# Looked-up rows: their sums folded in later, their gathers paced by TensorE, their buffers moved

## The edit

Four things are changed:

1. `peer_schedule` puts no look behind each eleventh unit of v's part, so the last look stands behind unit 121 and not 110. A gather whose look stands behind unit n, n over 8, now also waits in POOL's order until PE has used unit n - 8.
2. `sums` gets a place of its own, floats 20480 to 22528, clear of the copies. The four splits that go to `Tail.more` now wait only for the 192 looks, not for PE's fold.
3. PE's fold goes from unit 122 to two places behind it: the first half of the columns directly before `turn_back(0)`, the second directly before `turn_back(1)`. The wait for all looks goes with the first half.
4. In layer 0 SP issues three more weights between the units, at 236, 242 and 248. `AHEAD` moves the splits of places 117, 119 and 121 to 122, 123 and 124. The seventh weight (`diff_q0`+2) is no longer split there at place 125, but later, in a call that stands in the code of the next stage already (`lo_to(q_first + 2)`, and `hi_to` on ACT).

```diff
-        n = min(2 * LISTS - q, 1)
+        n = min(2 * LISTS - q, 1 if k % 11 != 10 else 0)
...
+LOOK_UNIT = {q: k for k in range(128) for q in LOOKS_AT[k]}
+LEAD = 8
...
-            copies = sums = several(R, 2, UNIT)
+            copies = several(R, 2, UNIT)
...
+            sums = several(region(big, 128 * DENSE), 2, UNIT)
...
-        place(W.first["diff_k0"] + 3, Tail.more[0], looked(0, 2 * LISTS), plain_used(0, 256 - LATE + 1))
+        place(W.first["diff_k0"] + 3, Tail.more[0], looked(0, 2 * LISTS))
         for i in range(3):
-            place(W.first["diff_q0"] + i, Tail.more[1 + i], looked(0, 2 * LISTS), plain_used(0, 256 - LATE + 1))
+            place(W.first["diff_q0"] + i, Tail.more[1 + i], looked(0, 2 * LISTS))
...
-        AHEAD = [{96: n, 104: n + 1, 114: n + 2, 117: n + 3, 119: n + 4, 121: n + 5, 125: n + 6}]
+        AHEAD = [{96: n, 104: n + 1, 114: n + 2, 122: n + 3, 123: n + 4, 124: n + 5}]
...
-                        e.wait_ge(*looked(l, 2 * LISTS))
-                        e.wait_ge(s_fold, 16 * (l + 1))
-                        for f in range(2):
-                            e.wait_ge(*ys[f].before)
-                            for i in range(2):
-                                e.matmul(ys[f].view, Peer.fold[:, 128 * i:128 * i + 128],
-                                         Peer.sums[i][:, f * 512:(f + 1) * 512], start=i == 0, stop=False)
...
+                def looked_up(f):
+
+                    if f == 0:
+                        e.wait_ge(*looked(l, 2 * LISTS))
+                        e.wait_ge(s_fold, 16 * (l + 1))
+                    e.wait_ge(*ys[f].before)
+                    for i in range(2):
+                        e.matmul(ys[f].view, Peer.fold[:, 128 * i:128 * i + 128],
+                                 Peer.sums[i][:, f * 512:(f + 1) * 512], start=i == 0, stop=False)
+
                 for k in range(128 - LATE, 128):
                     blocks(k, 1).then_inc(s_pused, 1)
                     if k == 124:
+                        looked_up(0)
                         turn_back(0)
+                looked_up(1)
                 turn_back(1)
...
             def look_up(l, q):
+                if LOOK_UNIT.get(q, 0) > LEAD:
+                    e.wait_ge(*plain_used(l, 128 + LOOK_UNIT[q] - LEAD))
...
-                    if i in (215, 220, 225):
+                    if i in (215, 220, 225) or l == 0 and i in (236, 242, 248):
```

## The program it belongs to

```python
def block(xc):                                   # for each token
    ...                                          # 128 of 16384 experts are chosen: idx, gate
    u_e = jnp.take(u, idx, axis=0)
    v_e = jnp.take(v, idx, axis=0)
    act = jax.nn.gelu(jnp.einsum('ted,td->te', u_e, xc))
    return jnp.einsum('te,ted->td', gate * act, v_e)
```

## The kernel as it stood

| | us |
|---|---|
| Median of three runs | 2105.57 (2104.73 to 2107.37) |
| The profiled execution | 2105.74 |
| Its span, first to last instruction | 2104.0 |
| PE busy | 2017.1 (96%) |
| DVE, ACT, POOL busy | 1383.1, 601.8, 656.1 |

### One profiled run, no edit

One profiled execution on the slowest core, in us unless ns is written; L12 is line 12 of the kernel. 1 busy time (PEld: TensorE's weight loads), 2 busy tenths in 40 slices (PEclk: granted clock), 3 DMA queues, 4 the chain that ended last, 5 costly groups with the idle time before them and its releaser, 6 DMA issues.

```text
span 2104.0 us, 32828 instructions
## 1 busy us (share of the span) xinstructions
PE 2017.1 (96%) x13084; PEld 1849.3 (88%) x13084; DVE 1383.1 (66%) x2724; ACT 601.8 (29%) x1171; POOL 656.1 (31%) x619
## 2 busy tenths in 40 slices
PE   9999999999999998979999999999999899999999
PEld 9878899999999888967689999999988898777887
DVE  7567499777754545248839977775544627877885
ACT  3455411233200000026531123320000104765554
POOL 1000003889853333000100388975342310000000
PEclk9999999999999999989999999999999999999999
DMA  7546489999999999724458999999999983343565
GB/s 268 181 140 210 159 291 358 407 398 369 383 408 409 409 408 409 284 90 141 151 187 255 357 408 402 364 389 408 409 409 406 409 328 124 101 140 121 190 192 168
DMA packets 169271, 612.40 MB, mean 291 GB/s; under 512 B 19984, under 2 KB 20096, under 8 KB 168864
## 3 DMA queue, kind: packets, MB, share of 16 engines
q1 hardware_dynamic: 107712, 391.63, 51.2%
q0 software_dynamic: 59984, 217.28, 26.6%
q10 hardware_dynamic: 1424, 1.41, 0.2%
HBM read 606.89 MB, written 1.05 MB: 289 GB/s over the span
## 4 chain that ended last, share of the span: by engine, by line
PE 75%; DMA 17%; DVE 4%; issue 2%; ACT 1%; SPq 0%; POOL 0%; ACTq 0%; DVEq 0%; POOLq 0%
PE ps L996 27%; PE ps L1027 14%; DMA plain<-in_peer_v 9%; DMA plain_in_xs<-in_peer_v 7%; PE ps L700 5%; PE ps L736 4%; PE ps L739 4%; PE ps L743 4%; PE ps L783 3%; PE ps L703 3%; PE ps L983 2%; PE ps L772 2%; PE ps L835 1%; PE ps L683 1%; PE ps L686 1%
## 5 line engine op out<-in xcount | busy, mean ns | idle before, releaser
L1027 PE MATMUL ps<-big,plain 128*128 128x160 f32 x2752 | 405.2, 305 | 20.7 <-DMA plain<-in_peer_v 16.1
L1027 PEld LDWEIGHTS ps<-big,plain 128*128 128x128 f32 x2752 | 383.4, 192 | 41.7 <-issue 21.1
L2530 DVE SCALAR_TENSOR_TENSOR big<-big 128x1024 f32<-128x1024 f32 x166 | 213.2, 1284 | 227.0 <-DMA big<-in_peer_v,big 225.3
L996 PE MATMUL ps<-big,plain 128*128 128x160 f32 x2496 | 357.2, 302 | 3.8 <-DMA plain<-in_peer_u 3.8
L996 PEld LDWEIGHTS ps<-big,plain 128*128 128x128 f32 x2496 | 345.8, 192 | 3.9 <-issue 3.9
L2110 DVE TENSOR_TENSOR lo<-raw,hi 128x1024 fp32r<-128x1024 f32 (+1 forms) x195 | 236.1, 1219 | 106.9 <-ACT hi L1506 106.2
L3212 POOL DMA_INDIRECT big<-in_peer_v,big x168 | 165.8, 987 | 288.8 <-DVE big L2530 274.2
L1506 ACT ACTIVATE hi<-raw 128x1024 fp32r<-128x1024 f32 (+1 forms) x195 | 204.7, 1055 | 152.0 <-PE ps L743 51.9
L996 PE MATMUL ps<-big,plain_in_xs 128*128 128x160 f32 x1600 | 234.3, 305 | 7.0 <-issue 7.0
L996 PEld LDWEIGHTS ps<-big,plain_in_xs 128*128 128x128 f32 x1600 | 225.1, 194 | 8.0 <-issue 8.0
L1027 PE MATMUL ps<-big,plain_in_xs 128*128 128x160 f32 x1344 | 198.8, 306 | 12.2 <-DMA plain_in_xs<-in_peer_v 9.7
(11 more groups left out here) (411 smaller groups left out, 2612.3 us busy)
## 6 DMA issues: line engine op xcount, KB each, us to landing
plain<-in_peer_v SPq DMA_DIRECT2D x172, 512.0 KB
plain<-in_peer_u SPq DMA_DIRECT2D x156, 512.0 KB
plain_in_xs<-in_peer_u SPq DMA_DIRECT2D x100, 512.0 KB
plain_in_xs<-in_peer_v SPq DMA_DIRECT2D x84, 512.0 KB
raw<-in_ret_vg SPq DMA_DIRECT2D x32, 512.0 KB
raw<-in_peer_q SPq DMA_DIRECT2D x24, 512.0 KB
raw<-in_ffn_up SPq DMA_DIRECT2D x22, 512.0 KB
raw<-in_ffn_down SPq DMA_DIRECT2D x22, 512.0 KB
```

The lines of the kernel that those rows point to most:

```text
L996: ins = e.matmul(u.view[:, j * DENSE:(j + 1) * DENSE], w[:, k, :], Peer.xT[:, k, :], start=k == 0, stop=k == 7)
L1027: ins = e.matmul(us[b // 2].view[:, b % 2 * DENSE:(b % 2 + 1) * DENSE], w[:, b * 128:(b + 1) * 128], experts[:, k, :], start=k == 0 and b ...
L2530: e.scalar_tensor_tensor(out=sums, in0=rows, scalar=w, in1=sums, op0=ALU.mult, op1=ALU.add).then_inc(s_looked, 1)
```

## Timing with the edit

Change in run time: -0.66%.

| | before | after |
|---|---|---|
| Median, us | 2106.20 (2104.73 to 2111.79, 6 runs) | 2094.13 (2088.93 to 2096.34, 6 runs) |
| The profiled execution, us | 2105.74 | 2090.1 |
| Its span, us | 2104.0 | 2088.3 |

The ratio is 0.9934, with a 95% interval of 0.9921 to 0.9946: 12 us by the medians, 15.7 us by the two profiled spans. The forecast was 14.0 us.

A forecast was written before the change was run, and what follows sets the result against it. PE, busy 2017 of 2104 us, was taken as the bound, so gains come from its waits and slow clock. 6.6 + 3.0 + 1.4 + 3.0 = 14.0 us off 2105.74 gives 2091.7 us, range 2084 to 2100.

The forecast's parts named there:

- The stall, layer 0: At `turn_back(0)`, PE's wait for DVE's copies of the banks goes: 6.6 us.
- The slow clock behind it: Layer 0, `turn_back(0)` and three half-units behind it: 7.8 us become 4.8 at full clock, 3.0 us gained.
- The fold's cover of 0.68 us, both layers: Before `turn_back(1)`, the fold's second half fills PE's wait for the copies: 0.7 us a layer, 1.4 in all.
- Last look further along, less the early loads, layer 0: Last gather lands at unit 116.5, not 112: 4.0 us at 0.89 a unit, less 3.2 for three weights: 0.8.
- Last look further along, layer 1: Last gather lands at unit 116.5 instead of 114, at 0.89 us a unit: 2.2 us gained.
- third rival: Layer 0's stall is not cured, as the last look comes too late; about 4 us gained, 2101 us; 6%.
- the slow stretch behind the stage: From 913.6 to 922.9 us, clock 0.50 behind waits for DVE: stays, counted as nothing; 3 us kept for the range.
- The early loads: Three weights issued at 236, 242 and 248 in layer 0 take full-pipe time: 3.2 us lost.
- SP's hold: SP's load at 248 is held for about three units; costs nothing while under seven units.
- fourth rival: Slower: SP held at 236, 242 or 248 until PE's loads run out; 2111 us at nine units beyond seven; 5%.
- The pacing: In v's part, ten gathers to eleven units give PE a 2.45 us period, against 2.56, and gathers end later.
- second rival: Only the stall goes: gathers leave gaps, early loads cost full price, or slow clock stays; 2095 to 2102 us; 17%.

The follow-up runs named there:

- the kernel with the waits alone: Kernel before, with `sums` in its own place and the four splits not waiting for PE; 2095.05 us, ratio 0.9952.
- the order and the waits alone: Kernel before plus one look left out in eleven and gathers paced at n - 8, its four splits at 122 to 125; 2102.26 us, ratio 0.9985.
- late pacing: Changed kernel without its three early loads, gathers waiting for unit n - 3 only for looks behind units over 60; 2081.59 us, run again 2086.24 us.

## Review

### Why the prediction was right, and where it was not

The time lies in the range, 2.4 us over the forecast, and the sum is made of the right parts. That the sum came so near is in part luck: the two terms of the last look were 3.0 us too low together, and the stretches outside v's parts lost 1.8 us. Held against the two profiled executions:

| Term | predicted, us | measured, us |
|---|---|---|
| The stall, layer 0 | 6.6 | 6.6 |
| The slow clock behind it | 3.0 | 3.2 |
| The fold's cover of 0.68 us, both layers | 1.4 | 1.4 |
| Last look further along, less the early loads, layer 0 | 4.0 - 3.2 = 0.8 | 2.2 |
| Last look further along, layer 1 | 2.2 | 3.8 |
| All else | 0 | -1.8 |
| Sum | 14.0 | 15.4, of 15.7 in the spans |

*The stall* went as worked out, and the kernel with the waits alone shows that the split's wait on PE was its whole cause. The third rival had it uncured; 10.48 us of idle DVE before the copies decide against it.

*The slow clock* was the stall's. From the first turn to the second fold, 891.20 to 895.79, the same three groups take 4.6 us, where they took 7.8; where the stall stays (the order and the waits alone), the first transposes take 2.08 us again. Predicted as well, the slow stretch behind the stage stayed: 3.56 and 2.05 us of waits for DVE stand before it in every kernel.

*The fold's cover* is shown by its removal: 0.68 us of wait comes back twice.

*The early loads* were priced at 3.2 us for what they take from a full pipe; without them the time is 4.0 us shorter by the medians and 2.8 in the trace. What the prediction left open was whether the cure needed them. It didn't: the stall is gone without them. They bought margin alone, 10.48 us of idle DVE before the copies, where the kernel without them has none.

*SP's hold* at 248 was there, 4.7 us or two units, and cost nothing. The fourth rival asked for over 13 units.

*The pacing* is the step that failed in its mechanism. The prediction put the later end of the gathers down to POOL's waits: "its gather starts when PE has used unit 113". In layer 0 it starts at unit 113.7 with the waits and at 113.8 without them, and in the changed kernel too it is DVE for which POOL waits last (5.78 us). The order of the looks does it, through a split between them that waits for PE. The section on the kernel says that DVE has no wait on PE in its looks; that is true of the looks, and was no longer true of the queue in which they stand. I asked only what the new waits would do, not what the new order would. In layer 1 the gather does start at unit 113.0, by the waits; but the last look is at 116.6 without them too, between 114.9 to 115.7 in the kernels with the old order and 117.0 to 117.5 with the waits. So a good part of the move is the order's there as well, and how it comes about in layer 1 I did not follow up. Only with a lead of 3 do the waits set the end in both layers.

Nor did the shares follow the count of ten gathers to eleven units. It gave PE a period of 2.45 us in the full stretch; from 658 to 853 us it was 2.66 before, 2.60 in the changed kernel and 2.63 without the waits (1173, 1199 and 1188 records in 195 us). No term of the sum rests on it.

*Its size* was also low. I took 116.5 of a range from 115.5 to 119, because paced gathers "no longer stand six deep". In layer 0 they still do, behind that split. And the start of layer 1 was read a unit early: at 1704.88 us PE was at unit 114, but the last look ended at 1707.24, at 114.9. At unit 118, 6 units x 0.89 - 3.2 = 2.1 us in layer 0, which is what was measured (2.2), and 2.6 x 0.89 = 2.3 in layer 1. There 3.8 were measured in this execution, but 3.0 in the same kernel's next one, and 2.5 and 2.3 in the two without the early loads, which touch layer 0 alone. So 0.89 us a unit stands, with some 1 us of scatter in a layer.

What speaks for 0.89 most is that it priced the order and the waits alone (5.5 us in layer 0 for 6.2 units) and the late pacing: 4.0 and 4.9 units further are 7.9 us, and 7.6 were measured. It supposes a full pipe, and the second rival's "gaps" are what happened where that wasn't so, with a lead of 3 from the start.

The medians' 12.1 us are less than the spans' 15.7. The profiled execution is among the fastest of the six, and the part of the span outside v's two parts is not the same length from one execution to the next (below).

### What to carry to other kernels

A wait that stands in the middle of an engine's order holds all that is queued behind it, so moving work past it is a pacing by itself; list the waits that a reordered item is moved past before pricing the ones that are added. Where two streams share a full pipe, price a shift by how far the compute engine has come when the other stream ends, not by the sum of the waits, and put the hold where the pipe can't run dry. Take a change apart: here three weights loaded early cost about 3 us and cured nothing, and the kernel without them, paced late, is 23 us faster than the kernel before, nearly twice the gain of the change.

### What the runs showed of the hardware

- The pipe gives gathers and unit loads half each as long as both have work: a look every 2.56 us, 512 KB at half of 409 GB/s, in the full stretch of the kernel before. The Trainium skill (DMA: Bandwidth & Descriptors, Queues, rings and completion order) says that each DMA engine goes round the queues that have work, a packet at a time. The trace agrees with the equal halves. What a hold on the gathers does, the runs show: waits with a lead of 8 left the pipe at 408 GB/s and the time as it was without them (2092.77 and 2092.44 us), and with a lead of 3 from the start it fell to 330 GB/s for 20 us.
- One program's time scatters by 2 to 13 us within a kernel, and the profiled executions suggest where. Up to layer 0's v part they take 578.1 to 582.9 us, between the two v parts 501.3 to 507.2, and after layer 1's 361.0 to 361.1 in all fourteen. The first and the last of these stretches hold the same code in all kernels; the middle one also holds the seventh weight's split where the fourth part of the change is in. So a single profile prices a stage, but not a kernel. The two longest sums (1451.1 and 1449.8 us, others 1440.5 to 1447.8) are both of the kernel with late pacing. The first stretch is at its longest there too (582.9 and 582.7 us), and nothing of the pacing comes before its end, so part of the length is not the pacing's. Whether it pays in the middle stretch (507.2 and 506.0 us) for what it gains in v's parts, or whether that is chance, stays open.
- PE's clock fell to 0.65 over the 7 us behind v's part in layer 0, in which PE was busy for 2.4 us. In the full stretch it fell behind some waits for loads and not behind others of the same length: in the changed kernel waits of 2.77 us ended at 793.3 and at 821.9 us, and the windows behind them have 0.50 and 1.00. The mean of 0.99 over 195 us hides the first.

```profile
792.90:796.20 3.30, 2.88 (x11) 2.91 (x12) 1.31 (x2) 0.00 (x0) 0.00 (x0) 0.50 1.02 407
821.90:825.30 3.40, 3.32 (x22) 3.10 (x23) 0.30 (x1) 0.00 (x0) 0.68 (x1) 1.00 1.03 411
```
